# One 512-column matmul for the high and low halves of the activations, on 256 tokens

**Profiler page.** How to read it: one execution, slowest core, us unless ns; L and a number is a source line. 1 busy time by engine, 2 the same in 40 slices (tenths; PEclk the granted TensorE clock), 3 DMA queues, 4 the chain that set the end, 5 groups by cost and what they waited for, 6 DMA issues and landing times. The chain is left out here.

```text
span 3632.1 us, 57499 instructions
## 1 busy us (share of the span) xinstructions
PE 3259.9 (90%) x24952; PEld 3123.1 (86%) x24952; DVE 2023.8 (56%) x1942; ACT 1203.8 (33%) x1068; POOL 161.8 (4%) x120
## 2 busy tenths in 40 slices
PE   2597565788999999989999999989989899999999
PEld 2496333688999999989999999989947899999999
DVE  7865998887754444464444444463334644444444
ACT  1233332233333333333333333333333333333333
POOL 0000652000000000000000000003000000000000
PEclk6798555699999999999999999999967999999999
DMA  8785002585755555545555555557702455555554
GB/s 298 261 278 175 0 0 98 197 306 199 267 200 186 186 187 187 188 144 178 175 176 176 175 174 174 173 138 173 179 0 96 149 188 187 186 187 188 185 185 139
DMA packets 328668, 630.02 MB, mean 173 GB/s; under 512 B 22324, under 2 KB 24008, under 8 KB 328280
## 3 DMA queue, kind: packets, MB, share of 16 engines
q1 hardware_dynamic: 328104, 626.00, 53.8%
q10 hardware_dynamic: 448, 2.39, 0.2%
HBM read 626.26 MB, written 2.10 MB: 173 GB/s over the span
## 5 line engine op out<-in xcount | busy, mean ns | idle before, releaser
L401 DVE TENSOR_TENSOR w_lo<-raw,w_hi 128x2048 fp32r<-128x2048 f32 x496 | 1138.5, 2296 | 1375.2 <-ACT w_hi L396 1374.8
L494 PE MATMUL ps<-act_hi,w_hi 128*128 128x256 f32 (+1 forms) x5760 | 1640.1, 285 | 73.4 <-DVE act_lo L574 43.0
L495 PE MATMUL ps<-act_lo,w_hi 128*128 128x256 f32 (+1 forms) x5760 | 1638.6, 284 | 0.0
L496 PE MATMUL ps<-act_hi,w_lo 128*128 128x256 f32 (+1 forms) x5760 | 1636.7, 284 | 0.0
L396 ACT ACTIVATE w_hi<-raw 128x2048 fp32r<-128x2048 f32 x496 | 950.2, 1916 | 1903.5 <-PE ps L496 1853.5
L494 PEld LDWEIGHTS ps<-act_hi,w_hi 128*128 128x128 f32 x5760 | 1094.7, 190 | 79.2 <-issue 48.5
L495 PEld LDWEIGHTS ps<-act_lo,w_hi 128*128 128x128 f32 x5760 | 1094.3, 190 | 0.0
L496 PEld LDWEIGHTS ps<-act_hi,w_lo 128*128 128x128 f32 x5760 | 1093.4, 190 | 0.0
L494 PE MATMUL ps<-hid_hi,w_hi 128*128 128x256 f32 (+1 forms) x2176 | 617.2, 284 | 11.9 <-DVE w_lo L401 8.6
L496 PE MATMUL ps<-hid_hi,w_lo 128*128 128x256 f32 (+1 forms) x2176 | 616.6, 283 | 0.0
L495 PE MATMUL ps<-hid_lo,w_hi 128*128 128x256 f32 (+1 forms) x2112 | 598.5, 283 | 0.0
(11 more groups left out here) (230 smaller groups left out, 1645.1 us busy)
## 6 DMA issues: line engine op xcount, KB each, us to landing
raw<-in_w_ada SPq DMA_DIRECT2D x96, 1024.0 KB, 5.1
raw<-in_ffn_w_gate SPq DMA_DIRECT2D x88, 1024.0 KB, 5.2
raw<-in_ffn_w_up SPq DMA_DIRECT2D x88, 1024.0 KB, 5.2
raw<-in_ffn_w_down SPq DMA_DIRECT2D x88, 1024.0 KB, 5.1
raw<-in_w_in SPq DMA_DIRECT2D x64, 1024.0 KB, 5.9
raw<-in_w_ffn_gate SPq DMA_DIRECT2D x44, 1024.0 KB, 5.2
raw<-in_w_ffn_up SPq DMA_DIRECT2D x44, 1024.0 KB, 5.2
raw<-in_w_ffn_down SPq DMA_DIRECT2D x44, 1024.0 KB, 5.1
```

Source lines behind the costliest of these rows:

```text
L401: dve.tensor_tensor(w_lo[b][:, :, :], raw[j % RING][:, :, :], w_hi[b][:, :, :].bitcast(F32), ALU.subtract).then_inc(lo_ready, 1)
L494: pe.matmul(o, whi, hi[:, k, cols], start=(k == 0), stop=False)
L495: pe.matmul(o, whi, lo[:, k, cols], start=False, stop=False)
L496: mm = pe.matmul(o, wlo, hi[:, k, cols], start=False, stop=(k == CK * p.cpg - 1))
```

**Timings so far.**

| | before |
|---|---|
| median time | 3633.84 us |
| span of the profiled execution | 3632.1 us |
| TensorE matmuls busy | 3259.9 us (90%), 24952 instructions |
| VectorE busy | 2023.8 us (56%) |
| ScalarE busy | 1203.8 us (33%) |
| w_lo subtractions on VectorE (L401) | 496, mean 2296 ns |
| w_hi roundings on ScalarE (L396) | 496, mean 1916 ns |
| TensorE at 1000 to 1500 us | busy 496.76 of 500, granted clock 0.99 |
| TensorE at 700 to 750 us (attention with conditioning chunks) | busy 45.09 of 50 |

**Computes.**

```python
h = modulate(rms(x, norm1_w), shift1, scale1);  proj = h @ w_in            # 2048 x 4096
y = gelu(s5_scan(u));  y_ssm = y * sigmoid(y @ w_glu)                      # 1024 x 1024
x = x + gate1 * (concat(y_ssm, y_att) @ w_out)                             # 2048 x 2048
x = x + gate2 * ((silu(h2 @ w_gate) * (h2 @ w_up)) @ w_down)               # hidden 5632: "ffn1"
# second block, 272 tokens
h = h + 0.5 * swiglu(rmsnorm(h), ...)                                      # hidden 5632: "ffn2"
z = rmsnorm(h) @ w_in_2                                                    # 272 tokens
h = h + mix @ w_out_2                                                      # 256 tokens
h = h + 0.5 * swiglu(rmsnorm(h), ...)                                      # "ffn3", 256 tokens
```

**Change tried.** High and low activations become two planes of one tensor. For phases on 256 tokens, the matmuls of w_hi with the high and with the low plane become one matmul of 512 columns into a whole PSUM bank; the one of w_lo stays at 256 columns and adds to the bank's first half. So the bank's halves are added when the group is read: by a `tensor_reduce` on VectorE (w_in, gate, up, glu), or by a second round of four multiply-adds (down, w_out, w_out_2). Silu, Sigmoid and the copy of w_in, which read PSUM on ScalarE before, now follow a fold on VectorE or are replaced by it. ffn2 and w_in_2 (272 tokens) stay as they are.

```diff
+        act_pair = at("act_pair", [P, 2, KT, T], F32R)
+        act_hi, act_lo = act_pair[:, 0, :, :], act_pair[:, 1, :, :]
...
+        def act_both(k):
+            return act_pair[:, :, k, SEQ_COLS]
+        def fold(dve, dst, half):
+            return dve.tensor_reduce(dst, ps[:, 4 * half:4 * half + 4, :].rearrange("p m (a n) -> p m n a", a=2), AX_X, ALU.add)
...
-                            pe.matmul(o, whi, hi[:, k, cols], start=(k == 0), stop=False)
-                            pe.matmul(o, whi, lo[:, k, cols], start=False, stop=False)
+                            if callable(lo):
+                                both = ps[:, 4 * half + m, :].rearrange("p (a n) -> p a n", a=2)
+                                pe.matmul(both, whi, lo(k), start=(k == 0), stop=False)
+                            else:
+                                pe.matmul(o, whi, hi[:, k, cols], start=(k == 0), stop=False)
+                                pe.matmul(o, whi, lo[:, k, cols], start=False, stop=False)
                             mm = pe.matmul(o, wlo, hi[:, k, cols], start=False, stop=(k == CK * p.cpg - 1))
...
+        def fold_out(dve, p, it, g):
...
+            fold(dve, dst, g % 2).then_inc(bank_free[g % 2], 1)
...
# gate_act
+                if cols == SEQ_COLS:
+                    act.wait_ge(bank_free[0], group_index(p, it, 0) + 1)
+                    act.activation(sig[:, :, 0:SEQ], sig[:, :, 0:SEQ], ACT.Silu).then_inc(sig_ready, 1)
+                    return
# gate_dve
+            if g == 0 and cols == SEQ_COLS:
...
+                fold(dve, sig[:, :, 0:SEQ], 0).then_inc(bank_free[0], 1)
...
+                if cols == SEQ_COLS:
+                    fold(dve, val[:, :, 0:n], 1).then_inc(bank_free[1], 1)
...
+                    dve.tensor_tensor(val[:, :, 0:n], sig[:, :, 0:n], val[:, :, 0:n], ALU.mult).then_inc(glu_mul, 1)
# add_dve, ahead of the four multiply-adds that were there
+                if cols == SEQ_COLS:
+                    for m in range(4):
...
+                        ins = dve.scalar_tensor_tensor(out=r, in0=ps[:, 4 * (g % 2) + m, n:2 * n], scalar=s, in1=r,
+                                                       op0=ALU.mult, op1=ALU.add)
+                    ins.then_inc(fold_step, 1)
+                    dve.wait_ge(fold_step, fold0(p) + p.groups * it + g + 1)
...
# w_in: the copy to proj moves from ScalarE to VectorE
-                flush = run_phase(act, "w_in", split_hi, bind(act, copy_out), lambda: norm_act(act, "norm1", 0))
+                run_phase(act, "w_in", split_hi, nothing, lambda: norm_act(act, "norm1", 0))
...
+                flush = run_phase(dve, "w_in", split_lo, bind(dve, fold_out), ...)
```

More of the change, by code:

```diff
@@ L168, in build @@
         act_at = cursor[0]
-        act_hi = at("act_hi", [P, KT, T], F32R)
-        act_lo = at("act_lo", [P, KT, T], F32R)
+        act_pair = at("act_pair", [P, 2, KT, T], F32R)
+        act_hi, act_lo = act_pair[:, 0, :, :], act_pair[:, 1, :, :]
         hid_at = cursor[0]
-        hid_hi = at("hid_hi", [P, KT, T], F32R)
-        hid_lo = at("hid_lo", [P, KT, T], F32R)
+        hid_pair = at("hid_pair", [P, 2, KT, T], F32R)
+        hid_hi, hid_lo = hid_pair[:, 0, :, :], hid_pair[:, 1, :, :]
         two_at = cursor[0]
@@ L281, in build @@
         sig_ready, glu_mul, hid_step, hid_ready = sem("sig_ready"), sem("glu_mul"), sem("hid_step"), sem("hid_ready")
+        fold_step, glu_sig = sem("fold_step"), sem("glu_sig")
         act_ready = sem("act_ready")
@@ L469, in bank, with hid_both, y_both @@
             return ps[:, 4 * half:4 * half + 4, 0:cols.stop - cols.start]
+        def act_both(k):
+            return act_pair[:, :, k, SEQ_COLS]
+        def hid_both(k):
+            return hid_pair[:, :, k, SEQ_COLS]
+        def y_both(k):
+            return hid_hi[:, k:k + 9:8, SEQ_COLS]
+        def fold(dve, dst, half):
+            return dve.tensor_reduce(dst, ps[:, 4 * half:4 * half + 4, :].rearrange("p m (a n) -> p m n a", a=2), AX_X, ALU.add)
         def counted(sem_, base_):
@@ L598, in copy_out @@
             group_done(act, p, it, g)
-            cols = SEQ_COLS if p.name == "w_in" else slice(0, T)
+            cols = slice(0, T)
             dst = proj[:, 4 * g:4 * g + 4, cols] if isinstance(it, int) and it == 0 else \
@@ L602, in copy_out @@
             act.activation(dst, bank(g % 2, cols), ACT.Copy).then_inc(bank_free[g % 2], 1)
+        def fold_out(dve, p, it, g):
+            group_done(dve, p, it, g)
+            dst = proj[:, 4 * g:4 * g + 4, SEQ_COLS] if isinstance(it, int) and it == 0 else \
+                proj[:, bass.ds(it * (4 * p.groups) + 4 * g, 4), SEQ_COLS]
+            fold(dve, dst, g % 2).then_inc(bank_free[g % 2], 1)
         FFNS = ("ffn1", "ffn2", "ffn3")
@@ L623, in gate_dve @@
         def gate_dve(dve, p, it, g):
+            cols = ffn_cols(p.name)
+            if g == 0 and cols == SEQ_COLS:
+                q = hid0(p) + it
+                group_done(dve, p, it, 0)
+                if not (isinstance(q, int) and q == 0):
+                    dve.wait_ge(hid_ready, q)
+                fold(dve, sig[:, :, 0:SEQ], 0).then_inc(bank_free[0], 1)
             if g == 1:
-                cols = ffn_cols(p.name)
                 n = cols.stop - cols.start
@@ L628, in gate_dve @@
                 group_done(dve, p, it, 1)
-                dve.wait_ge(bank_free[0], group_index(p, it, 0) + 1)
                 if not (isinstance(q, int) and q == 0):
                     dve.wait_ge(hid_ready, q)
-                dve.tensor_tensor(val[:, :, 0:n], sig[:, :, 0:n], bank(1, cols), ALU.mult).then_inc(bank_free[1], 1)
-                dve.wait_ge(bank_free[1], group_index(p, it, 1) + 1)
+                if cols == SEQ_COLS:
+                    fold(dve, val[:, :, 0:n], 1).then_inc(bank_free[1], 1)
+                    dve.wait_ge(bank_free[1], group_index(p, it, 1) + 1)
+                    dve.wait_ge(sig_ready, q + 1 - (sum(PARTS) if p.name.startswith("ffn3") else 0))
+                    dve.tensor_tensor(val[:, :, 0:n], sig[:, :, 0:n], val[:, :, 0:n], ALU.mult).then_inc(glu_mul, 1)
+                    dve.wait_ge(glu_mul, GLU_GROUPS + q + 1 - (sum(PARTS) if p.name.startswith("ffn3") else 0))
+                else:
+                    dve.wait_ge(bank_free[0], group_index(p, it, 0) + 1)
+                    dve.tensor_tensor(val[:, :, 0:n], sig[:, :, 0:n], bank(1, cols), ALU.mult).then_inc(bank_free[1], 1)
+                    dve.wait_ge(bank_free[1], group_index(p, it, 1) + 1)
                 hi = hid_hi[:, 0:4, cols] if isinstance(it, int) and it == 0 else hid_hi[:, bass.ds(4 * it, 4), cols]
@@ L648, in evac @@
                 group_done(dve, p, it, g)
+                if cols == SEQ_COLS:
+                    for m in range(4):
+                        k = 4 * g + m + it * (4 * p.groups)
+                        r = tile_ap(res, k, cols)
+                        s = scale[1] if scale[0] == "const" else (
+                            mod[:, scale[1] + k:scale[1] + k + 1] if isinstance(k, int) else mod[:, bass.ds(scale[1] + k, 1)])
+                        ins = dve.scalar_tensor_tensor(out=r, in0=ps[:, 4 * (g % 2) + m, n:2 * n], scalar=s, in1=r,
+                                                       op0=ALU.mult, op1=ALU.add)
+                    ins.then_inc(fold_step, 1)
+                    dve.wait_ge(fold_step, fold0(p) + p.groups * it + g + 1)
                 for m in range(4):
@@ L657, in add_dve, with fold0 @@
             return evac
+        FOLDED = ("w_out", "ffn1.down0", "ffn1.down1", "ffn1.down2", "w_out_2", "ffn3.down0", "ffn3.down1", "ffn3.down2")
+        GLU_GROUPS = 2
+        def fold0(p):
+            return 4 * FOLDED.index(p.name)
         def with_squares(count, evac):
@@ L700, in ffn_pe @@
                     after_up = None
-                products(pe, f"{f}.up{i}", act_hi, act_lo, cols, counted(act_ready, ready0))
+                short = f != "ffn2"
+                products(pe, f"{f}.up{i}", act_hi, act_both if short else act_lo, cols, counted(act_ready, ready0))
                 if after_up:
                     after_up(pe)
-                products(pe, f"{f}.down{i}", hid_hi, hid_lo, cols, counted(hid_ready, hid0(byname[f"{f}.up{i}"])))
+                products(pe, f"{f}.down{i}", hid_hi, hid_both if short else hid_lo, cols, counted(hid_ready, hid0(byname[f"{f}.up{i}"])))
         def ffn_act(act, f, pending, last):
@@ L770, in _ @@
                 root_act(act, "norm1")
-                flush = run_phase(act, "w_in", split_hi, bind(act, copy_out), lambda: norm_act(act, "norm1", 0))
-                flush()
+                run_phase(act, "w_in", split_hi, nothing, lambda: norm_act(act, "norm1", 0))
             @block.vector
@@ L801, in _ @@
                 link(dve, "dve", dve.tensor_tensor(gain[:, :], gain[:, :], vecs[:, V_N1:V_N1 + 16], ALU.mult))
-                run_phase(dve, "w_in", split_lo, nothing, lambda second: norm_dve(dve, "norm1", gain, 0, 0, second), accg1, norm=True)
```

(18 more changed lines are left out.)

**After the run.** Run time went up by 2.4%.

| | before | after |
|---|---|---|
| median time | 3633.6 us | 3722.7 us (3719.1 to 3725.6) |
| ratio | | 1.0244, 95% interval 1.0230 to 1.0259: slower |
| span of the profiled execution | 3632.1 us | 3717.1 us |
| instructions of TensorE's matmuls | 24952 | 19640 |
| VectorE busy | 2023.8 us | 2190.9 us |

The account below looks back on a forecast made before the run. TensorE was taken to bound the long matrix stretches; delays in weight preparation added 158 us, some 8 us of matmul gain came off, giving 3785 us, range 3680 to 3880 (slower 0.87).

Parts of the forecast that it names:

- The matmuls bound these stretches, and dropping a third of them is worth little: Long matrix stretches: TensorE bounds, no fixed cost per matmul; dropping a third of instructions on 332 chunks likeliest gains 0.
- the upper bound: Matmul gain at most 11 ns a matmul if columns go at 2.4 GHz: 0.18 us a chunk, 58 us in all.
- A fold takes 4.0 us: VectorE's strided reduction of 128x2048: 4.0 us, from 1.95 ns an element in a 1088-element reduction of 2.12 us.
- The forecast's worst case: If a reduction costs per output, a fold takes 5.9 us and the kernel near 3880 us.
- The gate group is 2.2 us late, the product group 2.5: Up phases: fold, Silu and product delay w_hi and w_lo, gate group 2.2 us late, product group 2.5.
- Doubled adds ahead of squares cost 20 us: Doubled adds ahead of squares: about 1.7 us for each of a dozen groups, 20 us.
- Glu and the phase ends: Evacuations in glu and at the ends of phases: 10 us added.
- w_in's folds cost 18 us: w_in: its eight folds, now on VectorE, add 18 us.
- the sum of 158 us: All added delays together: plain iterations, conditioning, w_in, doubled adds, glu and phase ends, before taking off 8 us of matmul gain.
- the 18 plain iterations: Up-phase iterations without conditioning, with late gate and product groups: 85 us.
- the four with conditioning: The four iterations of ffn1.up0 with conditioning: about 25 us.
- The other side: Folds of 2.3 us, evacuations almost fitting, 11 ns a dropped matmul: 58 us less against some 40 stalls, about 3615; faster 0.10.

**Why the prediction was right in its direction and too high in its size.**

In what follows, w_hi is ScalarE's rounding of a weight chunk and w_lo is VectorE's subtraction that gives its low part; the two together are a split. A chunk is 1 MB of weights. A fold is the new `tensor_reduce` that adds a bank's halves. In the up phases four chunks make a gate group (fold, then Silu on ScalarE) and the next four an up group (fold, then on VectorE the product of the two and its own rounding and low half).

**The main cause.** The kernel is 89 us slower (3722.7 against 3633.6) because the banks' halves are added in gaps of the weight preparation that were nearly full. w_hi and w_lo for the chunk after next must both be done within TensorE's time for one chunk, and what stands between two splits delays them when it is longer than the gap. With the same instructions, only placed one split later (Silu behind the next w_hi, the product in the next gap), the kernel took 3670.2 us against 3630.8 for the kernel before beside it: 50 of the 89 us were the place of the work and not its amount. Leaving out the second round of multiply-adds as well brought 27 us more (3643.6 against 3631.2), though that does take work away.

**"The matmuls bound these stretches, and dropping a third of them is worth little": right.** The step went from the chunk time of 5.65 us at 256 columns and 6.02 at 272 to a cost that is all columns. The chunk now takes 5.61 us: 2.1 ns for each matmul dropped, not 0 and far from the 11 ns of the upper bound. With the wide matmul alone the kernel took 3626.6 us against 3630.8. With the matmuls split again and all folds kept it took 3730.0 us, so the loss comes from the folds and adds. The Trainium skill, in "TensorE: Matmul & The Clock Gate", section "Back-to-back issue gap", puts a warm matmul of N columns, taken by itself, at N/2.4 ns plus about 2.5 ns. The fixed part agrees with the 2.1 ns here; by the whole rule one of 256 columns would take 109 ns, and in the stream of this trace it takes 117.7, so the columns go at about 0.45 ns each, and the measurement decides.

**"A fold takes 4.0 us": wrong, and this is the step that made the forecast too high.** It took 2.28 us, for 2048 elements read out of PSUM. The estimate carried over 1.95 ns an element from the reduction of squares, 2.12 us for 1088 elements, because both read with a stride. Nearer rows were w_lo, 2.29 us for the same 2048 elements, and the row maxima of the attention in the kernel before, reductions that read without a stride:

```profile
590.39 0.29 DVE L1370 TENSOR_REDUCE st<-lg 128x1 f32<-128x128 f32 x1
...
594.79 0.42 DVE L1370 TENSOR_REDUCE st<-lg 128x1 f32<-128x256 f32 x1
```

There 128 more elements cost 0.13 us, 1.0 ns each. The Trainium skill, in "VectorE: DVE Perf Modes", section "The perf-mode tier table", has `tensor_reduce` at one element a cycle whatever the source; the fold agrees with it, the reduction of squares does not. The forecast's worst case, a reduction that costs per output, has a slip of its own: 2.12 us for 272 outputs is 7.8 ns each, which makes 8.0 us for the fold's 1024 and not 5.9.

**"The gate group is 2.2 us late, the product group 2.5": the mechanism right, the sizes off.** TensorE lost 0.84 and 1.38 us. With 2.28 us in the same sums, the w_lo behind a gate group ends at 1.92 + 2.3 + 2.3 + 1.1 + 1.9 + 2.3 = 11.8 us after the chunk, due at 11.2, and the one behind a product group at 1.92 + 2.3 + 2.3 + 3.3 + 2.3 = 12.1: 0.6 and 0.9 us late. So most of the difference is the fold; the 0.2 and 0.5 us that the sums now lack are in part the hand-overs between instructions and engines that they leave out. The order of waits, the fold holding Silu and Silu holding the next w_hi, was as forecast: moving Silu alone brought 20 us. The up phases were forecast at 110 us and cost 48, or 53 with the matmuls split again.

**"Doubled adds ahead of squares cost 20 us": right, and about the right size.** Glu and the phase ends were put at 10. In the profiled runs, leaving the adds out gave 18 us in the three phases with squares (w_out, w_out_2 and the last down phase of the first feed-forward layer) and 8 at phase ends. In the other down phases the two rounds take 2.8 to 3.3 us and fit.

**"w_in's folds cost 18 us": too high, mostly by the same fold.** w_in took 4 us more, and 7 with the matmuls split again. Eight folds that are 1.7 us shorter are 14 us less; no run took w_in apart.

**What luck did.** The fold's error was larger than the forecast's 62 us. With 2.28 us in all its terms, the sum of 158 us becomes about 68 (23 for the 18 plain iterations, 11 for the four with conditioning, 4 for w_in, 20 and 10), and the forecast about 3694 us, 29 below what was measured. With the matmuls split again and the folds kept, those terms measured 34, 19, 7 and about 39 us. So terms that were too small hid a third of the fold's error. The other side was reasoned with the right fold (2.3 us) and still missed: it put the stalls at some 40 us, where 99 were measured, and it needed a gain of 11 ns a matmul, where 2.1 were measured.

**Still open.** About 12 us are left by the medians (8 by the table's phases in that profile) with both changes of place and without the second adds: 3.3 us in w_in, 3.6 in glu, 3.4 in w_out and about 5 in the down phases, at whose start the last product still follows its fold in one gap, set against 5 us won in the up phases and 1.6 in w_out_2. In glu the fold, Sigmoid and product follow one another with nothing to hide them; no run took w_in, glu or w_out apart further.

**What to carry to other kernels.**

Before work is moved onto an engine that is half idle, find the loop that its idle time belongs to. Here VectorE was busy for 56% of the span, but the 4.2 us of preparing the high and the low part of the weights (1.92 on ScalarE, 2.29 on VectorE) in each 5.65 us chunk left room for less than 5 us between two splits (2 x 5.65 - 1.92 - 2.29 - 2.29), and less on ScalarE as soon as it waited for VectorE. If extra work is needed, spread it over as many gaps as there are, and let an in-order engine issue its part of the loop first and the waiting instruction after it. And read from two sizes in the trace whether an instruction has a fixed cost, before counting on a gain from fewer and larger ones.

**What the runs showed of the hardware that was not expected.**

- The same instruction form had two paces. The fold, 128x1024 out of 128x2048 with pairs read 1024 bytes apart in PSUM, took 2.28 us, 1.1 ns an element; the reduction of squares, 128x272 out of 128x1088 with fours read 1088 bytes apart in SBUF, took 2.12 us, 1.95 ns an element. Row maxima of 128 and 256 elements without a stride, which also read SBUF, took 0.29 and 0.42 us, 1.0 ns for each further element. So reading SBUF is not by itself what makes a reduction slow; no run told the stride and the number of elements per output apart.
- At a granted clock of 1.00, matmuls in fp32r went at about 0.45 ns a column in both kernels (117.7 ns for 256, 125.4 for 272, about 233 for 512, which is 5.61 us over 16 pairs, less 117.7 ns), not at the 0.417 ns of 2.4 GHz. The runs do not show why.
